# Order, engine and slots of the weight differences in the seven-product down blocks of a two-layer encoder

### Which function is being tuned?

```python
D_MODEL, D_FF = 1024, 2816

def swiglu(x, w_gate, w_up, w_down):
    return (jax.nn.silu(x @ w_gate) * (x @ w_up)) @ w_down

def encoder_layer(x, ffn1, mix_pre_g, mixer_fn, mixer_params, mix_post_g, ffn2):
    x = x + 0.5 * rms_norm(swiglu(rms_norm(x, pre1), wg1, wu1, wd1), post1)
    x = x + rms_norm(mixer_fn(rms_norm(x, mix_pre_g), *mixer_params), mix_post_g)
    x = x + 0.5 * rms_norm(swiglu(rms_norm(x, pre2), wg2, wu2, wd2), post2)
    return x
```

### What does the change do?

The first group's B21 is now split into its parts ahead of the differences, as soon as its own slot is free for 5 us of the estimated clock (`MIX_AHEAD`; 7 us before, and for all four slots). VectorE makes T2 of that group as before. In the second group GpSimd makes T1 and T3 in their slots (`mix_t`), right behind which come the splits of T1 and T3; ScalarE copies T1 to the scratch place (`mix_keep`); VectorE then makes T4 alone with two operations (`mix_last`), as B21 + (T1 - B22). The loads and the order of the products are as before. `place_units` carries the order of slots from one SwiGLU to a following sub-layer instead of starting anew, and starts the second SwiGLU with reversed slots.

```diff
@@ -108,6 +108,8 @@
 MIX_NO, AUX = {}, set()
 FIRST_TURN = (1, 0, 0, 1, 0, 0)
+FIRST_SLOTS = [(3, 2, 1, 0) if b == 2 else (0, 1, 2, 3) for b in range(len(SUBS))]
+MIX_AHEAD = 5.0
 def place_units():
@@ -115,7 +117,9 @@
     for b, kind in enumerate(SUBS):
         UNIT0.append(len(SLOT))
-        free, turn = [list(range(4)), list(range(4, 8))], FIRST_TURN[b]
+        turn = FIRST_TURN[b]
+        if b == 0 or SUBS[b - 1] != "ffn":
+            free = [[FIRST_SLOTS[b][i] for i in range(4)], [4 + FIRST_SLOTS[b][i] for i in range(4)]]
         def group(names, loaded=4, after=(0, 1, 2, 3)):
             slots = free[turn % 2]
@@ -158,8 +162,16 @@
 WHERE = [sum(LOADED[:u]) for u in range(UNITS)]
 TASKS = []
 for _u in range(UNITS):
-    TASKS += ([("sums", _u)] if _u in SUM_NO else [("mix_sums", _u)] if _u in MIX_NO else [])
-    TASKS += [("split", _u)] if _u not in AUX else []
+    if _u - 1 in AUX:
+        TASKS += [("split", _u), ("mix_sums", _u - 1)]
+    elif _u in SUM_NO:
+        TASKS += [("sums", _u), ("split", _u)]
+    elif _u in MIX_NO:
+        TASKS += [("mix_t", _u), ("split", _u)] if _u not in AUX else []
+    elif _u - 2 in MIX_NO and _u - 2 not in AUX:
+        TASKS += [("mix_last", _u - 2), ("split", _u)]
+    else:
+        TASKS += [("split", _u)]
 SPLITS = [sum(_i not in AUX for _i in range(_u + 1)) for _u in range(UNITS)]
@@ -285,12 +297,14 @@
             if until is None:
                 first = max([i for i in (*SUM_NO, *MIX_NO) if i <= u], default=-9)
-                need = range(u, u + 4) if kind in ("sums", "mix_sums") else (() if u < first + 4 else (u,))
+                need = {"sums": range(u, u + 4), "mix_sums": (u, u + 2, u + 3), "mix_t": (u, u + 1),
+                        "mix_last": (u + 2, u + 3)}.get(kind, (u,) if u - 1 in AUX or u >= first + 4 else ())
+                lead = MIX_AHEAD if first in MIX_NO else ahead
                 if any(before(i) is not None and (before(i) not in self.free_at or self.clock < self.free_at[before(i)]
-                                                  + (ahead if LOADED[i] else 0.0)) for i in need):
+                                                  + (lead if LOADED[i] else 0.0)) for i in need):
                     break
             self.add(0.0, kind, u)
-            if kind == "mix_sums" and u in AUX:
+            if kind == "mix_sums":
                 self.free(u, "mix", MIX_NO[u] + 1)
             self.task += 1
             if until is None:
...
@@ -1142,9 +1156,11 @@
                     n, first = unit_columns(u), sum_group(u)
                     of = mix_group(u)
                     if of in AUX and u == of + 2:
-                        pool.wait_ge(mix_w, 7 * (MIX_NO[of] // 2) + 1)
+                        pool.wait_ge(mix_w, 4 * (MIX_NO[of] // 2) + 1)
+                    elif of is not None and of not in AUX and u == of:
+                        pool.wait_ge(mix_copied, MIX_NO[of] + 1)
                     elif of is not None and of not in AUX and u == of + 2:
-                        pool.wait_ge(mix_w, 7 * (MIX_NO[of] // 2) + 6)
+                        pool.wait_ge(mix_w, 4 * (MIX_NO[of] // 2) + 3)
                     if first is not None:
                         pool.wait_ge(w_sum, 4 * SUM_NO[first] + 4)
                     pool.tensor_tensor(w_lo[:, s, 0:n], w_stage[:, s, 0:n], w_hi[:, s, 0:n].bitcast(F32),
@@ -1161,6 +1177,15 @@
                     pool.tensor_tensor(b2[:, 0:WIDE], b2[:, WIDE:], b2[:, 0:WIDE], ALU.subtract).then_inc(w_sum, 1)
                     pool.wait_ge(w_sum, n + 2)
                     pool.tensor_tensor(t4[:, 0:WIDE], b1[:, WIDE:], t12[:, WIDE:], ALU.subtract).then_inc(w_sum, 1)
+                elif kind == "mix_t":
+                    u, = at
+                    n, (b11, b12, b22) = 2 * (MIX_NO[u] // 2), [w_stage[:, SLOT[u + i], :] for i in range(3)]
+                    for i in range(2):
+                        pool.wait_ge(w_loaded[SLOT[u + i]], 16 * LOADS[u + i])
+                    pool.tensor_tensor(b11, b12, b11, ALU.subtract).then_inc(mix_t, 1)
+                    pool.wait_ge(w_loaded[SLOT[u + 2]], 16 * LOADS[u + 2])
+                    pool.wait_ge(mix_t, n + 1)
+                    pool.tensor_tensor(b12, b22, b12, ALU.subtract).then_inc(mix_t, 1)
                 elif kind == "gain":
                     b, t = at
@@ -1561,9 +1586,11 @@
             def split(u):
                 s, n, first, of = SLOT[u], unit_columns(u), sum_group(u), mix_group(u)
                 if of in AUX and u == of + 3:
-                    act.wait_ge(mix_w, 7 * (MIX_NO[of] // 2) + 2)
-                elif of is not None and of not in AUX and u != of + 2:
-                    act.wait_ge(mix_w, 7 * (MIX_NO[of] // 2) + {0: 5, 1: 3, 3: 7}[u - of])
+                    act.wait_ge(mix_w, 4 * (MIX_NO[of] // 2) + 2)
+                elif of is not None and of not in AUX and u == of + 3:
+                    act.wait_ge(mix_w, 4 * (MIX_NO[of] // 2) + 4)
+                elif of is not None and of not in AUX and u < of + 2:
+                    act.wait_ge(mix_t, 2 * (MIX_NO[of] // 2) + u - of + 1)
                 elif first is None or u == first:
                     act.wait_ge(w_loaded[s], 16 * LOADS[u])
                 else:
@@ -1617,17 +1644,20 @@
             def mix_sums(u):
-                b12 = u if u in AUX else u + 1
-                act.wait_ge(w_loaded[SLOT[b12]], 16 * LOADS[b12])
+                act.wait_ge(w_loaded[SLOT[u]], 16 * LOADS[u])
                 b, c0 = next((at[1], at[2]) for at, i in UNIT.items() if i == u)
                 n = FFN_BLOCKS.index((c0, 4))
-                if u not in AUX:
-                    act.wait_ge(mix_w, 7 * (MIX_NO[u] // 2) + 2)
-                elif FFN_BLOCKS[n - 1][0] in MIXED:
-                    act.wait_ge(mix_w, 7 * (MIX_NO[u] // 2))
+                if FFN_BLOCKS[n - 1][0] in MIXED:
+                    act.wait_ge(mix_w, 4 * (MIX_NO[u] // 2))
                 else:
                     act.wait_ge(y_done, work.d[b, n - 1, TILES - 1, 1] + 1)
-                act.activation(mix_place(), w_stage[:, SLOT[b12], :], ACT.Copy).then_inc(mix_copied, 1)
+                act.activation(mix_place(), w_stage[:, SLOT[u], :], ACT.Copy).then_inc(mix_copied, 1)
+
+            def mix_keep(u):
+
+                act.wait_ge(mix_t, 2 * (MIX_NO[u] // 2) + 1)
+                act.wait_ge(mix_w, 4 * (MIX_NO[u] // 2) + 2)
+                act.activation(mix_place(), w_stage[:, SLOT[u], :], ACT.Copy).then_inc(mix_copied, 1)
             def mix_sum(b, c, part):
...
@@ -1994,25 +2026,23 @@
             def mix_sums(u):
-
-                n, slots = 7 * (MIX_NO[u] // 2), [w_stage[:, SLOT[u + i], :] for i in range(4)]
+                n, (b11, b22) = 4 * (MIX_NO[u] // 2), [w_stage[:, SLOT[u + i], :] for i in (2, 3)]
                 dve.wait_ge(mix_copied, MIX_NO[u] + 1)
-                for i in (2, 3) if u in AUX else (0, 2, 3):
-                    dve.wait_ge(w_loaded[SLOT[u + i]], 16 * LOADS[u + i])
-                if u in AUX:
-                    _, _, b11, b22 = slots
-                    dve.tensor_tensor(mix_place(), mix_place(), b11, ALU.subtract).then_inc(mix_w, 1)
-                    dve.wait_ge(mix_w, n + 1)
-                    dve.tensor_tensor(b22, b22, mix_place(), ALU.subtract).then_inc(mix_w, 1)
-                else:
-                    b11, b12, b22, b21 = slots
-                    dve.tensor_tensor(b12, b22, mix_place(), ALU.subtract).then_inc(mix_w, 1)
-                    dve.tensor_tensor(mix_place(), mix_place(), b11, ALU.subtract).then_inc(mix_w, 1)
-                    dve.wait_ge(mix_w, n + 4)
-                    dve.tensor_copy(b11, mix_place()).then_inc(mix_w, 1)
-                    dve.tensor_tensor(mix_place(), b22, mix_place(), ALU.subtract).then_inc(mix_w, 1)
-                    dve.wait_ge(mix_w, n + 6)
-                    dve.tensor_tensor(b21, b21, mix_place(), ALU.subtract).then_inc(mix_w, 1)
+                dve.wait_ge(w_loaded[SLOT[u + 2]], 16 * LOADS[u + 2])
+                dve.tensor_tensor(mix_place(), mix_place(), b11, ALU.subtract).then_inc(mix_w, 1)
+                dve.wait_ge(w_loaded[SLOT[u + 3]], 16 * LOADS[u + 3])
+                dve.wait_ge(mix_w, n + 1)
+                dve.tensor_tensor(b22, b22, mix_place(), ALU.subtract).then_inc(mix_w, 1)
+
+            def mix_last(u):
+
+                n, (b22, b21) = 4 * (MIX_NO[u] // 2), [w_stage[:, SLOT[u + i], :] for i in (2, 3)]
+                dve.wait_ge(mix_copied, MIX_NO[u] + 1)
+                dve.wait_ge(w_loaded[SLOT[u + 2]], 16 * LOADS[u + 2])
+                dve.tensor_tensor(mix_place(), mix_place(), b22, ALU.subtract).then_inc(mix_w, 1)
+                dve.wait_ge(w_loaded[SLOT[u + 3]], 16 * LOADS[u + 3])
+                dve.wait_ge(mix_w, n + 3)
+                dve.tensor_tensor(b21, mix_place(), b21, ALU.add).then_inc(mix_w, 1)
             def mix_sum(b, c, part):
...
```

(6 more changed lines are left out.)

### Where does the old version spend its time?

How to read it: one execution, slowest core, us unless ns; L and a number is a source line. 1 busy time by engine, 2 the same in 40 slices (tenths; PEclk the granted TensorE clock), 3 DMA queues, 4 the chain that set the end, 5 groups by cost and what they waited for, 6 DMA issues and landing times.

```text
span 2788.9 us, 37275 instructions
## 1 busy us (share of the span) xinstructions
PE 2660.0 (95%) x14260; PEld 2466.3 (88%) x14260; DVE 1688.3 (61%) x2918; ACT 1038.5 (37%) x1700; POOL 1668.2 (60%) x888
## 2 busy tenths in 40 slices
PE   8999999999989999999999999998999999999998
PEld 8898898899979898889899898898899798988988
DVE  5645645679866545654774545638766575456455
ACT  4233333444343233333432333344344333333333
POOL 2576687658443678669546587684211326766876
PEclk9999999999999999999999999999999999999999
DMA  3122323322312122232311322341001221233223
GB/s 127 65 69 91 98 85 96 108 93 93 118 56 104 61 77 75 91 106 91 128 69 62 105 76 84 99 151 61 19 24 31 68 91 61 71 97 91 85 90 121
DMA packets 68865, 236.22 MB, mean 85 GB/s; under 512 B 8784, under 2 KB 12368, under 8 KB 68688
## 3 DMA queue, kind: packets, MB, share of 16 engines
q1 hardware_dynamic: 61296, 211.12, 23.0%
q10 hardware_dynamic: 7392, 22.71, 2.2%
HBM read 218.78 MB, written 12.58 MB: 83 GB/s over the span
## 4 chain that ended last, share of the span: by engine, by line
PE 65%; DVE 13%; POOL 11%; issue 9%; ACT 2%; DMA 0%; ACTq 0%; POOLq 0%; DVEq 0%; SPq 0%
PE ps L1203 21%; PE ps L1204 21%; PE ps L1205 21%; POOL w_lo L1150 7%; DVE raw_sum L2078 2%; DVE sum L2078 1%; POOL w_stage L1160 1%; POOL w_stage L1158 1%; POOL w_stage L1163 1%; POOL w_stage L1161 1%; ACT w_hi L1571 1%; PE ps L1346 1%; DVE y L2102 1%; PE ps L1503 1%; DVE y L2085 1%
## 5 line engine op out<-in xcount | busy, mean ns | idle before, releaser
L1150 POOL TENSOR_TENSOR w_lo<-w_stage,w_hi 128x1024 fp32r<-128x1024 f32 (+1 forms) x491 | 1113.3, 2295 | 814.7 <-ACT w_hi L1571 808.4
L1203 PE MATMUL ps<-xn,w_hi 128*128 128x384 f32 x1920 | 643.8, 335 | 2.4 <-issue 1.6
L1204 PE MATMUL ps<-xn,w_hi 128*128 128x384 f32 x1920 | 642.2, 334 | 0.0
L1205 PE MATMUL ps<-xn,w_lo 128*128 128x384 f32 x1920 | 641.8, 334 | 0.0
L1571 ACT ACTIVATE w_hi<-w_stage 128x1024 fp32r<-128x1024 f32 (+1 forms) x491 | 470.3, 987 | 334.1 <-POOL w_stage L1161 194.9
L1203 PEld LDWEIGHTS ps<-xn,w_hi 128*128 128x128 f32 x1920 | 360.4, 188 | 5.1 <-issue 4.3
L1204 PEld LDWEIGHTS ps<-xn,w_hi 128*128 128x128 f32 x1920 | 360.4, 188 | 0.8
L1205 PEld LDWEIGHTS ps<-xn,w_lo 128*128 128x128 f32 x1920 | 360.4, 188 | 0.0
L1203 PE MATMUL ps<-sum,w_hi 128*128 128x384 f32 x864 | 289.6, 335 | 0.1
L1204 PE MATMUL ps<-sum,w_hi 128*128 128x384 f32 x864 | 288.9, 334 | 0.0
L1205 PE MATMUL ps<-sum,w_lo 128*128 128x384 f32 x864 | 288.9, 334 | 0.0
(11 more groups left out here) (259 smaller groups left out, 4990.3 us busy)
## 6 DMA issues: line engine op xcount, KB each, us to landing
w_stage<-weights SPq DMA_DIRECT2D x359, 512.0 KB, 3.6
x_kept<-x ACTq DMA_DIRECT2D x18, 512.0 KB, 2.6
x<-x_kept ACTq DMA_DIRECT2D x18, 512.0 KB, 6.9
g_pre<-rows SPq DMA_DIRECT2D x7, 512.0 KB, 4.8
spread_w<-spread_in SPq DMA_DIRECT2D x6, 576.0 KB, 6.7
late_spread_w<-spread_in SPq DMA_DIRECT2D x6, 576.0 KB, 5.8
x<-x_in SPq DMA_DIRECT2D x6, 512.0 KB, 8.0
g_post<-rows SPq DMA_DIRECT2D x6, 512.0 KB, 3.9
```

Of the source, the lines that this page charges most:

```text
L1150: pool.tensor_tensor(w_lo[:, s, 0:n], w_stage[:, s, 0:n], w_hi[:, s, 0:n].bitcast(F32), ALU.subtract).then_inc(w_split, 1)
L1203: pe.matmul(out, a[0], m[0], start=start, stop=False, skip_group_check=chained)
L1204: pe.matmul(out, a[0], m[1], start=False, stop=False, skip_group_check=chained)
L1205: return pe.matmul(out, a[1], m[0], start=False, stop=stop, skip_group_check=chained)
```

### How fast was the old version?

| | before |
|---|---|
| median of 3 runs | 2794.76 us (2792.65 to 2797.36) |
| profiled execution, its own time | 2790.73 us |
| its span in the trace | 2788.9 us |
| granted TensorE clock, mean | 0.981 |
| PE busy | 2660.0 us (95%) |
| PE weight load busy | 2466.3 us (88%) |
| DVE busy | 1688.3 us (61%) |
| POOL busy | 1668.2 us (60%) |
| ACT busy | 1038.5 us (37%) |

### What was predicted before the run?

The prediction took TensorE to bound the kernel: 72.5 us of waits removed, 5 us left for A12's low part, some 5 us lost in blocks with later splits, so 62 us saved, 2732 us (range 2716 to 2768).

### Faster or slower?

Faster: a run takes 0.77% less time than it did.

The kernel after takes 2770.43 us (median of 5 runs, 2769.65 to 2781.89), the kernel before 2794.76 us beside it. The ratio is 0.9923, with a 95% interval of 0.990 to 0.9946: faster by 24 us, or 0.8%, where 62 us were forecast (2732 us, in a range of 2716 to 2768).

The account below looks back on a forecast made before the run.

Parts of the forecast that it names:

- the first wait: In front of the A products, 27.1 us in 12 mixed blocks: splitting B21 earlier leaves 0.4 us a block.
- T1 comes in time: Second group on GpSimd: T1's low part there by about 335 us, before TensorE asks near 338.
- GpSimd has room: In the mixed blocks, GpSimd's added work for T1 and T3, 55 us, falls into its idle time.
- the second wait: In front of the S products, TensorE waits 45.4 us for T1's low part; all of it was to go.
- The strongest way to the other side: Mixed blocks: 5 us lead stalls ScalarE and GpSimd behind loads; 83 us against 72.5, about 2805 us; slower 0.07.

### Why was the prediction right in direction and wrong in size?

The forecast took 62 us off the time before, to 2732 us (2716 to 2768), by removing two waits of TensorE in each of the 12 mixed blocks. The kernel took 2770.4 us, 24 us less than before: one of the two waits went, the other grew.

**What made the kernel faster is the first group's part: the split of B21, a weight quarter that needs no difference, moved ahead of the differences.** With that part alone the kernel took 2775.4 us against 2793.1 before (ratio 0.9937), 17.7 us less, and the whole change 2770.4 against 2794.8 (0.9923); the intervals overlap. The second group's part, T1 and T3 on GpSimd and T4 on VectorE, was to remove a wait for GpSimd (45.4 us before, 52.9 us with the first part alone), and put a longer one for VectorE in its place (63.9 us).

**Right: the first wait**, in front of the products whose left operand is A12 or A11 (27.1 us in all). I put it down to B21's split coming late, and forecast 0.4 us a block for what would remain, the low part of A12. The wait fell to 11.8 us, that is to 1.0 us a block, and what ends it is A12's low part. Twelve times 0.6 us is 7 us of miss.

**Right: T1 comes in time, and GpSimd has room.** T1's low part was to be there at about 335 us in the traced block, and it ended at 335.42; no product of the block waits for it or for T3's. GpSimd's added work was put at 55 us and is 57.6, with no new wait for GpSimd in the kernel after.

**Wrong: that the second wait is removed.** The step that failed is that the wait in front of the S products, those whose left operand is one of the sums S1 to S4 (45.4 of the 72.5 us of waits that were to go), disappears when T1 comes in time. It became 63.9 us, 5.3 us a block, and is now one for VectorE. The prediction followed T1 alone and did not ask what else these products need: they take over the PSUM banks of the A11 product, so VectorE must first have evicted A11's tiles into `y`. In the kernel before the last of these evictions began at 336.46 us in the traced block, and VectorE's five operations for the differences came behind, from 337.07. In the kernel after three things stand in VectorE's order between A11's first and second tile: a short wait for ScalarE (0.55 us), the low parts of S4, and the remaining 2.45 us for T4, which the change itself put there. The low parts of S4 grew besides from 0.55 us each to 1.17 and 2.70, because GpSimd now computes at that moment. Before, GpSimd was idle from 332.65 to 341.85 us: the idle time that the prediction meant to fill was what kept VectorE's operations short. Two runs separate the terms: with T4 alone moved later the wait was 34.4 us and the kernel took 2750.3 us; with GpSimd's low part of T1 held until S4 was done the two operations took 0.55 us each again, the wait was 30.6 us, and the kernel took 2729.8 us. That is 2.5 and 2.8 of the 5.3 us a block. With T4 and S4 both moved behind A11's evictions the wait was zero and the kernel took 2721.7 us.

**Missing: the clock.** The sum had waits only. In the span, waits in the mixed blocks rose by 3.2 us (72.5 to 75.7), waits in front of the transposes of `y` at the starts of sub-layers fell by 4.8 (29.7 to 24.9), and TensorE's busy time fell by 18.3 with the same matmuls. The matmuls of the A products give 10.8 of these (261.17 to 250.34 us): before, the granted clock was 0.50 behind the first wait of 2.3 us in seven of the twelve blocks, and now, with 1.0 us of wait left, in none. Those of the S products take 2.9 us more (125.4 to 128.3), since their wait is longer. The down projections that are not mixed take 5.5 us less (338.8 to 333.3); what causes that is not shown. So the gain that was measured is the first wait and the clock behind it, and the gain that was forecast for the second wait didn't come.

**The strongest way to the other side** (ScalarE and GpSimd standing in order behind loads, as the first group is now prepared with a lead of 5 us instead of 7) didn't happen: ScalarE's waits for weight loads went from 17.3 to 22.8 us in the whole span, and none of it shows as a wait of TensorE.

The Trainium skill, SBUF — State Buffer, section "Who interferes with whom", says that a VectorE instruction with two SBUF inputs contends with a GpSimd instruction that reads SBUF, and one with at most one SBUF input (outside its two-port modes) doesn't; it calls the ports that the two engines share an exclusive lock, and has the order of issue decide which of the two blocks. The traces agree. In the kernel after, the first S4 operation ended at 335.83, 0.41 us behind the GpSimd operation that was running when it began, and the second at 338.46, 0.41 us behind the next one, which ended at 338.05. The operations with one input in PSUM (L2070, 0.55 us; L2093, 0.68 us) beside a running GpSimd kept their lengths.

What stays open: how much of the last 5 us between the first part alone and the whole change is real, as the intervals overlap. Between these two traces the second wait is 11.0 us longer (52.9 to 63.9), and the waits in front of the transposes are 11.3 us shorter (36.2 to 24.9), so two effects may cancel; what shortens the latter isn't shown, and the carried-over order of slots was not tried by itself.

### What carries over to other kernels?

When the operand that a product waits for is made earlier, list what else that product needs (here a PSUM bank) and what stands before it in the order of the engine that gives it free; the next wait there bounds the gain. When a run of operations is split up, look at what its pieces now stand in front of. Before work is put into GpSimd's idle time, look at which VectorE operations with both inputs in SBUF run in that time and whether something urgent stands behind them: holding GpSimd back for 2.81 us in the traced block made this kernel about 40 us faster than the change without that hold. Price a wait of TensorE with the slow matmuls behind it, from the busy time of the same matmuls, all their lines taken together, with and without the wait.

### What did the runs show of the hardware?

- A VectorE operation of 128x384 with both inputs in SBUF took 0.55 us with GpSimd idle, 1.18 us and 2.70 us beside GpSimd operations of about 2.4 us; the 128x768 one took 0.95 us with GpSimd idle (T4 later) and 1.29 us (T1's low part behind S4), 1.45 us (before) and 2.45 us (after) beside it. In all twelve blocks of these three kernels it ended 0.81 or 0.82 us behind the GpSimd operation that was running when it began. It goes both ways: in the kernel before, GpSimd's next operation, begun while the 128x768 one was under way, took 3.1 us, against about 2.4 us otherwise.
- The length of a wait between dense matmuls alone doesn't say whether the clock falls. The waits of 2.24 to 2.31 us in front of the A products of the kernel before were followed by the lower level in seven of twelve blocks, waits of 1.75 to 2.07 us (T4 and S4 later) in nine of twelve, and those of 0.9 to 1.0 us that the change left in none. Behind 2.52 us of wait in one run the granted clock was 0.50, and behind 2.83 us in another it stayed at 1.00. The windows with the wait's end and those behind it, in the run with T1's low part behind S4:

```profile
334.00:336.00 2.00, 0.93 (x3) 0.73 (x4) 2.00 (x4) 1.54 (x2) 2.00 (x2) 0.82 0.00 0
336.00:338.00 2.00, 2.00 (x6) 1.59 (x5) 1.62 (x3) 1.19 (x2) 2.00 (x2) 0.50 0.04 8
```

and in the run with T4 later:

```profile
336.00:338.00 2.00, 0.74 (x3) 0.66 (x4) 2.00 (x4) 0.00 (x0) 0.19 (x1) 1.00 0.00 0
338.00:340.00 2.00, 2.00 (x10) 1.62 (x10) 1.86 (x3) 0.00 (x0) 0.00 (x0) 1.00 0.04 8
```
